# Hybrid encoder layer on eight cores: the gates' products one quarter earlier, and ScalarE's exponentials and logarithm between the same two Silus

**Trace summary.** The page is one execution under the profiler, slowest core; times in us unless marked ns, Lnnn a source line. Parts: engine busy times, 40 slices in busy tenths (PEclk is TensorE's granted clock), DMA queues, the critical chain, the costliest instruction groups (busy, mean ns, idle before and its releaser), DMA issues.

```text
span 1313.0 us, 26802 instructions; the slowest of 8 cores (1294.5 to 1313.0 us)
## 1 busy us (share of the span) xinstructions
PE 1096.4 (84%) x9376; PEld 809.4 (62%) x9376; DVE 637.8 (49%) x1241; ACT 573.4 (44%) x1147; POOL 426.3 (32%) x434
## 2 busy tenths in 40 slices
PE   0269988898988688887568877899999999999996
PEld 0147767787665455554355554677686867768683
DVE  3337778988463345446567757332232323222231
ACT  2277666667555465565456556212121312212120
POOL 1515766876533201100134534013131212213102
PEclk9979989999999899899879989899999999999998
DMA  9964885452499777625577874501010100101000
GB/s 288 230 240 146 221 229 194 148 174 66 114 144 151 109 152 129 137 66 178 159 269 253 271 244 157 209 1 65 1 65 1 65 33 33 65 1 65 1 33 32
DMA packets 47410, 168.78 MB, mean 129 GB/s; under 512 B 5296, under 2 KB 13232, under 8 KB 44336
## 3 DMA queue, kind: packets, MB, share of 16 engines
q1 hardware_dynamic: 40656, 126.81, 28.6%
q0 software_dynamic: 4752, 24.53, 13.3%
q10 hardware_dynamic: 1872, 15.73, 3.8%
HBM read 162.06 MB, written 46.82 MB: 159 GB/s over the span
## 4 chain that ended last, share of the span: by engine, by line
PE 59%; DMA 12%; issue 8%; DVE 8%; ACT 7%; POOL 3%; SPq 1%; ACTq 0%; DVEq 0%; POOLq 0%
PE psum L932 23%; PE psum L954 12%; PE psum L628 5%; DMA x<-xp 4%; DMA x_s<-xb 3%; PE psum L716 2%; PE psum L882 2%; PE psum L608 2%; PE psum L703 2%; DVE cv L1389 2%; PE psum L611 2%; DMA m_t<-m 2%; DMA qT_s<-qT_own 2%; POOL xs L1798 2%; ACT cv L1057 1%
## 5 line engine op out<-in xcount | busy, mean ns | idle before, releaser
L932 PE MATMUL psum<-hfT,Wfi 128*128 128x256 bf16 x2816 | 313.0, 273 | 3.6 <-DVE hfT L1702 3.1
L932 PEld LDWEIGHTS psum<-hfT,Wfi 128*128 128x128 bf16 x2816 | 275.7, 98 | 38.4 <-issue 4.6
L1738 DVE TENSOR_TENSOR gu<-psum,sg 128x256 bf16<-128x256 f32 x176 | 73.9, 424 | 210.3 <-ACT sg L1301 208.9
L1301 ACT ACTIVATE sg<-psum 128x256 f32<-128x256 f32 x176 | 66.5, 383 | 238.6 <-PE psum L932 235.9
L1798 POOL TENSOR_SCALAR xs<-x,st 128x1024 f16<-128x1024 f32 x55 | 159.1, 2892 | 9.7 <-POOL st L1792 9.7
L954 PE MATMUL psum<-Wfo,gu 128*128 128x512 bf16 x704 | 153.3, 379 | 0.0
L628 PE MATMUL psum<-hT,Wk 128*128 128x258 bf16 x1024 | 127.5, 279 | 9.5 <-DVE cv L1392 7.1
L954 PEld LDWEIGHTS psum<-Wfo,gu 128*128 128x128 bf16 x704 | 68.9, 98 | 81.4
L628 PEld LDWEIGHTS psum<-hT,Wk 128*128 128x128 bf16 x1024 | 99.5, 100 | 25.0 <-issue 10.3
L1949 POOL TENSOR_TENSOR xb<-tt,xb 128x1024 f32<-128x1024 f32 x12 | 28.2, 2349 | 226.7 <-DVE tt L1761 226.7
L594 PE MATMUL psum<-ident_h,xs 128*128 128x128 f16 x512 | 42.6, 232 | 70.7 <-POOL xs L1798 50.7
(11 more groups left out here) (245 smaller groups left out, 1817.3 us busy)
## 6 DMA issues: line engine op xcount, KB each, us to landing
x<-xp SPq DMA_DIRECT2D x67, 512.0 KB, 4.9
wm<-w_mod SPq DMA_DIRECT2D x32, 512.0 KB, 4.6
wfi_s<-w_fi POOLq DMA_DIRECT2D x16, 704.0 KB, 16.1
Wfi<-wfi_s ACTq DMA_DIRECT2D x7, 1408.0 KB, 9.0
xb<-xp SPq DMA_DIRECT2D x16, 512.0 KB, 5.5
out<-oo SPq DMA_DIRECT2D x16, 512.0 KB, 2.9
x_s<-xb SPq DMA_DIRECT2D x13, 512.0 KB, 6.1
Wfo<-wfo_s SPq DMA_DIRECT2D x2, 2816.0 KB, 17.8
```

What stands on the lines that cost most here:

```text
L932: ins = pe.matmul(banks[m % 4][:, half * 256:(half + 1) * 256], lhsT=Wfi[kc][:, c0:c0 + 128], rhs=hfT_ring[gi % 2][:, kc, :], start=(kc == ...
L1738: dve.tensor_tensor(out=gu[f], in0=banks[m % 4][:, 256:512], in1=sg_ring[m % 3], op=ALU.mult).then_inc(s_gu, 1)
```

**Starting point.**

| what | value |
|---|---|
| time, median of 3 runs (range) | 1311.38 us (1309.54 to 1317.26) |
| profiled execution: its time, its span | 1314.55 us, 1313.0 us |
| TensorE matmul busy | 1096.4 us (84%) |
| VectorE busy | 637.8 us (49%) |
| ScalarE busy | 573.4 us (44%) |
| mean granted TensorE clock, slowest core | 0.956 of full speed |
| one Silu of a k chunk on ScalarE (line 1040) | 0.62 us |

**Reference program.**

```python
proj = hmix @ w_in                                  # k_m, v_m, gates among its columns
k_m = silu(centred_dwconv(k_m, conv_w, conv_b))     # width 3, along the tokens
logf = log_sigmoid(f_pre)                           # Exp, then Ln(1 + .)
bcum = cumsum(logf)
a = b_last - bcum + ig
w = exp(a - a_max)                                  # weights of the keys
kv_c = einsum('bchs,bchsk,bchsv->bchkv', w, kc, vc)
```

**Patch.** In even foreign steps `gt` and `gc` move from quarters 1 and 2 to quarters 0 and 1. ScalarE finishes the last Silu of the step before ahead of `gates`, leaves it out behind the first k chunk, and takes `weights` in quarter 1 just before the first Silu of this step instead of in quarter 3.

```diff
 def lagged(S, i):
 
     e = []
-    g = i - (S < 12)
+    g = i
     if 2 <= S <= 12 and S % 2 == 0 and 0 <= g < 2:
         e.append((("gt", "gc")[g], S // 2 - 1))
...
                 if i == 0 and S == 12:
                     gates(5)
-                if i == 3 and S in (2, 4, 6, 8, 10):
-                    weights(S // 2 - 1)
                 act.wait_ge(s_mm["v"], n)
...
                 if i == 0 and S in (2, 4, 6, 8, 10):
+                    finish(4 * S - 1)
                     gates(S // 2 - 1)
                 if i == 2 and S == 12:
                     weights(5)
...
                 act.activation(out=cv_ring[c % 3], in_=b[:, :, 0:256], func=AF.Identity, bias=cb_c[:, ch:ch + 1],
                                scale=cw_t[:, min(S // 4, 3), ch, 0:1]).then_inc(s_cv0, 1)
-                if c:
+                if kind == "k" and j == 1 and S in (2, 4, 6, 8, 10):
+                    weights(S // 2 - 1)
+                if c and not (j == 0 and S in (2, 4, 6, 8, 10)):
                     finish(c - 1)
```

**After the run.** The kernel now needs 0.78% more time.

The changed kernel takes 1323.05 us (median of 21 runs), the kernel before 1312.92 us on the same chip: ratio 1.0078, 95% interval 1.0062 to 1.0093, some 10 us slower. The forecast was 1313.5 us with a range of 1308 to 1320; the time lies outside it.

The account below looks back on a forecast made before the run. TensorE was taken to pace foreign steps once x arrives; 5.8 us lost against 5.6 at step 6, perhaps 1 us lost at step 10, nothing at steps 2 and 4, a microsecond for clock: 1313.5 us, range 1308 to 1320.

Parts of the forecast that it names:

- The length of the wait: At step 6, TensorE idle 3.6 us before the gates' first product, behind value eviction, Silu, table load, Exp and Ln.
- Nothing won at step 6, perhaps 1 us lost at step 10: Even foreign steps: 5.8 us lost against 5.6 at step 6; step 10's fourth quarter is hardly disturbed before the change.
- I add a microsecond for a clock that may fall in the longer idle time: TensorE's clock may fall during the longer wait at the gates' first product; a microsecond added to the forecast time.
- Steps 2 and 4 lie beside waits for x, which absorb either: In steps 2 and 4, waits for x of up to 19.91 us absorb either order's loss.
- The rival, ScalarE's new order: Theory from the experiments: ScalarE's new order itself costs the time, by later Silus, evictions and convolutions; no chance given.

**Why the prediction was wrong.**

**The main cause.** The first product that sums the gates' logarithms depends on a logarithm of ScalarE, and the change put it in front of the first k convolution, so TensorE stood idle behind its values for 3.39 us in steps 6 and 10 and 5.83 us in step 8. On most cores its clock fell towards the end of that idle time or just behind it and stayed at half speed for some 3 to 6 us. With the product behind that convolution and all else of the change kept, the kernel took 0.998 of the time before (0.9953 to 1.0007) in place of 1.0078. The forecast named this wait as the thing to fear; it failed in the total, a loss of 2 us in place of 10. That total had three terms: 1 us for steps 6 to 11, 1 us for the clock, nothing for steps 2 to 5. By the traces, on the mean of the cores, steps 6 to 11 lost 6.6 us, 4.4 of them with the clock up and 2.2 by a clock that fell more than before, and steps 2 to 5 lost 4.1. All three terms were too small.

**The length of the wait: right.** It was summed from the Silu, the table load and the two small activations, 3.6 us at step 6. It measured 3.39; in the kernel before the values end at 208.76 us, not near 208.5 as the sum had it, which is about the difference. The quarter it gives, 8.5 us, was 8.36 wherever the clock stayed up.

**"Nothing won at step 6, perhaps 1 us lost at step 10": the first step that failed.** The forecast said that the second quarter of an even step would take what the third had taken, 1.8 us over a plain one, and the others 4.5 us. In step 6 the second took 5.82 us on core 7 (6.18 where the clock stayed up) in place of 7.48 and the third 4.48 in place of 6.18, as said. But the fourth was to fall from 5.41 to 4.5 and rose to 6.09. The saving of two table loads did not show there; TensorE waited 1.44 us for VectorE's transposes, 0.76 before, and VectorE stood behind three updates of the states and a convolution. In step 10 the second quarter took 7.35 us and not 6.2, because TensorE waited another microsecond for VectorE's `carry`, which had moved forward with the products. With the clock up step 6 so lost 1.6 us and step 10 lost 1.9.

**Step 8: left out of the sum.** The sum spoke of steps 6 and 10. At step 8 VectorE is late already in the kernel before, by its border mask of 3.35 us. The moved Silu and the gates both stand behind VectorE's last convolution, so its lateness reached TensorE in the idle 5.83 us. The step as a whole lost 0.9 us with the clock up and 2.1 with the clock as it was.

**"I add a microsecond for a clock that may fall in the longer idle time": the second step that failed.** It was a term of the sum sized without a row. With some 3 us of work put into the wait, which left the logarithm as late as it was, the first quarter of step 6 fell from 11.04 us to 8.36 on core 7 at a granted clock of 1.00, and steps 6 to 11 from 135.5 us to 131.3 on the mean of all cores: 4.2 us on account of the clock. The kernel before lost some 2.0 us to its clock in the same steps (step 6 took 23.54 us on three cores at clock 1.00 and 24.89 to 25.20 on the five others), so 2.2 us are new, and another 2.1 us came in steps 2 and 3, where it had lost none. The time of the kernel with the filled wait, 1.006 of before (1.0025 to 1.0094), does not by itself tell it from the changed kernel; the traces do. The half level was to be seen in the profile of before, in the second quarter of step 8, where TensorE had been idle for 1.80 us and, after 5 us of work, for 2.75 more. Here is that stretch of the kernel before:

```profile
252.04 0.61 PE L639 MATMUL psum<-ident_b,kT 128*128 128x128 bf16 x8 [1.80 <-DVE kw L1433]
...
260.00 1.02 PE L650 MATMUL psum<-vaug,kw 128*128 128x129 bf16 x8 [2.75 <-DVE hT L1358]
```

```profile
258.00:259.00 1.00, 0.00 (x0) 0.00 (x0) 0.91 (x2) 0.99 (x3) 1.00 (x1) 1.00 1.03 406
259.00:260.00 1.00, 0.00 (x1) 0.04 (x2) 1.00 (x3) 1.00 (x4) 1.00 (x1) 0.70 0.87 352
260.00:261.00 1.00, 1.00 (x9) 0.96 (x10) 1.00 (x3) 0.66 (x2) 0.73 (x2) 0.50 0.04 16
```

The granted clock takes two values in these rows, 1.00 and 0.50, with mixtures only where a stretch holds a change. The Trainium skill, on its page "TensorE: Matmul & The Clock Gate", Part 1, lists two states of the clock gate, an effective 1.2 GHz and 2.4 GHz. The two levels of these rows, one half of the other, agree with that.

**"Steps 2 and 4 lie beside waits for x, which absorb either": the third step that failed.** The long waits for x were read off the chain as if they covered steps 2 to 5. They begin at 143.65 us, in step 3, and step 2 had begun at 120. In step 2 TensorE sets the pace and the wait of 3.28 us is not absorbed: steps 2 and 3 took 41.5 us on the mean of the cores in place of 36.65, 2.8 us of it without the clock (39.42 us with the wait filled). Step 4 did absorb its wait: steps 4 and 5 took 46.6 us in place of 47.3. With the new order in steps 2 and 4 alone the kernel took 1.0035 of the time before (1.0016 to 1.0054), with it in steps 6, 8 and 10 alone 1.0044 (1.002 to 1.0069). These add up to the whole, 1.0078.

**The rival, ScalarE's new order.** With the Silu alone moved the kernel took 1.0018 (0.9988 to 1.0049), with the products alone moved 1.0047 (1.0017 to 1.0078). The traces give the moved Silu 2.1 us in steps 6 to 11 and the moved products 5.2; its interval alone would leave it more than half of the loss. But the kernel of 0.998 above has ScalarE's new order in full, so that order costs nothing that can be seen once the product stands behind the convolution. How much belongs to the interplay of the two, these intervals don't say.

**What the change was worth without the wait.** The Trainium skill, on "ScalarE: Activation LUTs", section "Table sets: the hidden batching unit", advises gathering activations by table set; the change does that, and the trace agrees that it works: 10 instructions and 11.6 us of ScalarE fewer. But ScalarE was busy 44% of the span, and what it handed back was no time of the kernel as long as the product that waits for its result stood in front of other work. With the product moved back behind the convolution, steps 6 to 11 took 126.1 us in place of 128.9 before, while steps 2 and 3 still took 38.7 in place of 36.65; the whole kernel's 0.998 is not told apart from no change.

**What to carry to other kernels.**

When a small product that depends on another engine is moved forward in an in-order engine's list, ask what stands behind it that could have run first: one convolution of 1.92 us put ahead of it turned a ratio of 1.0078 into 0.998. Price an idle gap of TensorE from its length alone up to its length plus the work behind it at half clock, and look in the profile of before, on all cores, for a gap of like length and the granted clock after it. Such gaps of before are a cost already paid, so only the difference belongs to the change. Add up every step that the change touches, also one that looks disturbed already. Say for each step of a loop which engine paces it before calling a wait absorbed; a chain entry covers only the stretch from its own start.

**What the runs showed of the hardware.**

Useless work kept the clock up at no cost in the quarter's time: 28 products of 128x256 took 3.22 us of an idle 3.39, the convolution behind them ran in 1.92 us in place of 3.65, and the quarter took 8.36 us, as on the cores of the changed kernel whose clock had stayed up. A gain in the kernel's time is not shown (1.006, 1.0025 to 1.0094, beside 1.0078). Whether the clock falls is not fixed by the length of the gap. In the changed kernel the same idle 3.39 us ended in first quarters of step 6 from 8.36 us (cores 2 and 3) to 11.04 us (cores 6 and 7). In the kernel before, an idle 2.50 us in step 6 left the second quarter at 7.48 us on cores 0, 4 and 7 and stretched it to 9.15 us on core 2. A gap is therefore better priced by a range than by one number.
